# Reordering taps, last norm and final scaling in an eight-core hybrid gMLP / gated-DeltaNet step

**Profiler page.** How to read it: one execution, slowest core, us unless ns; L and a number is a source line. 1 busy time by engine, 2 the same in 40 slices (tenths; PEclk the granted TensorE clock), 3 DMA queues, 4 the chain that set the end, 5 groups by cost and what they waited for, 6 DMA issues and landing times.

```text
span 778.8 us, 16866 instructions; the slowest of 8 cores (752.0 to 778.8 us)
## 1 busy us (share of the span) xinstructions
PE 694.4 (89%) x6712; PEld 663.3 (85%) x6712; DVE 472.1 (61%) x977; ACT 417.2 (54%) x950; POOL 220.4 (28%) x365
## 2 busy tenths in 40 slices
PE   2857999899999998999898879979999999999995
PEld 2857988789898888888887868859999999999994
DVE  3674657558576774757757365488666566654442
ACT  5648594654856667572573735355644444445331
POOL 2132725027152452512735822133200000000001
PEclk9989898979999999999997979898888888888888
DMA  8702231301303022020313320153445544455521
GB/s 205 239 27 94 47 119 14 116 8 15 111 12 121 12 50 80 11 66 12 92 58 91 93 83 28 56 168 109 163 162 162 160 154 156 156 176 184 179 82 57
DMA packets 56518, 76.52 MB, mean 98 GB/s; under 512 B 39256, under 2 KB 41304, under 8 KB 54520
## 3 DMA queue, kind: packets, MB, share of 16 engines
q1 hardware_dynamic: 56440, 75.45, 31.9%
HBM read 72.02 MB, written 3.42 MB: 97 GB/s over the span
## 4 chain that ended last, share of the span: by engine, by line
PE 52%; DVE 20%; ACT 15%; issue 7%; POOL 3%; DMA 2%; DVEq 1%; ACTq 0%; SPq 0%; POOLq 0%
PE bank L1873 14%; PE bank L1875 13%; PE bank L1874 13%; DVE work L1519 8%; ACT work L1153 2%; PE bank L1992 2%; ACT x L1099 2%; DVE cin_sb L1479 2%; ACT m_sb L1263 2%; DVE work L1673 2%; DMA x<-x_tokens 2%; DVE state_p_sb L1691 1%; PE bank L2069 1%; ACT work L1183 1%; ACT x L1140 1%
## 5 line engine op out<-in xcount | busy, mean ns | idle before, releaser
L1873 PE MATMUL bank<-x,kv 128*128 128x260 f32 (+3 forms) x1048 | 327.7, 313 | 35.0 <-DVE kv L1508 14.3
L1874 PE MATMUL bank<-x,kv 128*128 128x260 f32 (+3 forms) x1048 | 316.0, 302 | 0.0
L1875 PE MATMUL bank<-x,kv 128*128 128x260 f32 (+3 forms) x1048 | 316.0, 301 | 0.0
L1873 PEld LDWEIGHTS bank<-x,kv 128*128 128x128 f32 x1048 | 216.9, 207 | 41.8 <-DVE cin_sb L1479 14.5
L1874 PEld LDWEIGHTS bank<-x,kv 128*128 128x128 f32 x1048 | 217.2, 207 | 0.4 <-issue 0.2
L1875 PEld LDWEIGHTS bank<-x,kv 128*128 128x128 f32 x1048 | 216.9, 207 | 0.0
L1519 DVE SCALAR_TENSOR_TENSOR work<-cin_sb,cols_sb,work 128x256 f32<-128x256 f32 (+1 forms) x204 | 129.2, 633 | 38.2 <-ACT work L1153 27.8
L1807 DVE TENSOR_TENSOR kv<-kv 128x1024 fp32r<-128x1024 f32 (+1 forms) x66 | 87.2, 1322 | 71.3 <-ACT kv L1384 71.2
L1384 ACT ACTIVATE kv<-kv 128x1024 fp32r<-128x1024 f32 (+1 forms) x80 | 89.4, 1118 | 34.2 <-PE bank L1875 32.5
L1153 ACT ACTIVATE work<-cin_sb,cols_sb 128x256 f32<-128x256 f32 (+1 forms) x68 | 34.7, 510 | 109.3 <-DVE cin_sb L1479 109.3
L983 POOL TENSOR_TENSOR x<-x 128x520 fp32r<-128x520 f32 (+1 forms) x28 | 36.8, 1315 | 143.8 <-ACT x L1140 143.6
(11 more groups left out here) (254 smaller groups left out, 1061.6 us busy)
## 6 DMA issues: line engine op xcount, KB each, us to landing
kv<-w_items SPq DMA_DIRECT2D x66, 512.0 KB, 4.0
kv<-w_down SPq DMA_DIRECT2D x16, 704.0 KB, 4.2
x<-x_tokens SPq DMA_DIRECT2D x8, 1024.0 KB, 9.0
x<-x_prefix SPq DMA_DIRECT2D x6, 1040.0 KB, 6.7
work<-w_kv SPq DMA_DIRECT2D x8, 512.0 KB, 9.1
x<-x_own SPq DMA_DIRECT2D x1, 1120.0 KB, 6.9
out_y<-x SPq DMA_DIRECT2D x4, 272.0 KB, 2.2
x<-x_prefix SPq DMA_DIRECT2D x4, 260.0 KB, 4.9
```

What stands on the lines that cost most here:

```text
L1873: pe.matmul(out, w_h, x_h, start=start, stop=False)
L1874: pe.matmul(out, w_h, x_l, start=False, stop=False)
L1875: return pe.matmul(out, w_l, x_h, start=False, stop=stop)
```

**Starting point.**

- time, median of 3 runs (lowest to highest): 777.09 us (772.39 to 782.2)
- the profiled execution: own time, span of its slowest core: 780.47 us, 778.8 us
- fastest core of that execution: 752.0 us
- PE busy (matmul): 694.4 us, 89%
- DVE busy: 472.1 us, 61%
- ACT busy: 417.2 us, 54%
- POOL busy: 220.4 us, 28%
- chain that ended last: PE 52%, DVE 20%, ACT 15%, issue 7%, POOL 3%

**Task.**

```
h = rms_norm(x, norm1);  p = h @ w_in                    # q, k, v, z, u_A, v_A, beta, a
q, k, v = silu(causal_conv4(q, k, v))                    # four taps per channel
# gated DeltaNet, chunk by chunk, for each head
delta = beta * v - w(k, beta, decay) @ S                 # triangular solve, then the state part
o     = q_dec @ S + attn @ delta
S     = g_last * S + k_dec^T @ delta
y_b   = rms_norm(o, gdn_norm) * silu(z)
y_a   = rms_norm(gelu(u) * (ws @ gelu(v) + bs), gmlp_norm)
x     = x + concat(y_a, y_b) @ w_o
h2    = rms_norm(x, norm2)
x     = x + (silu(h2 @ w_gate) * (h2 @ w_up)) @ w_down
y     = rms_norm(x, final_norm)
```

**Patch.** Four edits. (1) In the prefix units, the projection block that precedes the state part of the first chunk is issued with the taps held, so that on VectorE the four instructions of `solve_state` come ahead of one channel block's three taps, which follow right behind. (2) GpSimd's subtraction for a weight block of 128x1024 is issued as four instructions of 128x256. (3) Before the output projection, the norm of the last chunk moves ahead of the last gate projection, and the gate's own steps (`late_muls`) move ahead of the scaling of the first chunk and of the sample. (4) The last quarter of the final scaling, which GpSimd did beside VectorE, is done by VectorE behind the other three.

```diff
--- before.py
+++ after.py
@@ -59,6 +59,7 @@
 EARLY = 2
 STAGES = 4
 X_PARTS = 4
+W_PARTS = 4
 
 COL_N1, COL_N2, COL_NF = 0, KC, 2 * KC
 COL_CONV = 3 * KC
@@ -311,15 +312,15 @@
             f()
             add("out_norm", OWN_U, 0)
             add("out_norm", SAMPLE, 0)
+            add("out_norm", OWN_U, 1)
             f()
             add("w_split", W_O + 2)
             add("w_load", W_O + 2 + RING)
+            late_muls()
             add("out_scale", OWN_U, 0)
             add("out_scale", SAMPLE, 0)
-            late_muls()
             late_taps(4)
             add("gate_out", 0)
-            add("out_norm", OWN_U, 1)
             add("out_scale", OWN_U, 1)
             add("gate_out", 1)
             add("y_split", 1)
@@ -375,7 +376,7 @@
         add("diagonals", u)
         add("inverse_start", u)
         subs += substitution(u)
-        f()
+        held_taps()
         chain("solve_state", 0)
         late_taps(1)
         add("gates", nxt)
@@ -751,7 +752,7 @@
             o_norm_ready yb_ready z_step z_exp_ready z_under z_kept z_sigmoid u_gelu ya_ready sq_a_ready ra_ready
             y_ready y_hi_ready y_lo_ready gmlp_lo_ready w_hi_ready w_lo_ready res_loaded mix_done x1_ready x1n_ready
             x1_hi_ready x1_lo_ready sq1_ready sum_step ss1_pe ln_1 r1_ready gate_pe up_pe tg_ready silu_done
-            tu_ready act_ready act_hi_ready act_lo_ready down_pe x2_ready out_ready last_ready x2_weighted stored
+            tu_ready act_ready act_hi_ready act_lo_ready down_pe x2_ready out_ready x2_weighted stored
             ws_ready down_half""".split()
         s = {x: nc.alloc_semaphore(name=x) for x in names}
         raw_loaded = [nc.alloc_semaphore(name=f"raw_loaded{i}") for i in range(RING)]
@@ -929,7 +930,7 @@
 
             def finish():
                 for i, own in enumerate(OUT_PARTS):
-                    sp.wait_ge(*((s["out_ready"], i + 1) if i < len(OUT_PARTS) - 1 else (s["last_ready"], 1)))
+                    sp.wait_ge(s["out_ready"], i + 1)
                     sp.dma_start(d["out_y"][:, own], x1[:, own]).then_inc(s["stored"], 16)
                 sp.wait_ge(s["stored"], 16 * (3 + len(OUT_PARTS)))
                 sp.wait_ge(s["v_stored"], 16)
@@ -1033,7 +1034,10 @@
                     if i == VECTOR_LOW + 1:
                         pool.wait_ge(s["w_lo_ready"], i)
                     pool.wait_ge(s["w_hi_ready"], i + 1)
-                    pool.tensor_tensor(lo, raw_of(i), hi.bitcast(F32), ALU.subtract).then_inc(s["w_lo_ready"], 1)
+                    for part in range(W_PARTS):
+                        own = slice(part * KC * P // W_PARTS, (part + 1) * KC * P // W_PARTS)
+                        last = pool.tensor_tensor(lo[:, own], raw_of(i)[:, own], hi[:, own].bitcast(F32), ALU.subtract)
+                    last.then_inc(s["w_lo_ready"], 1)
 
             def y_split(part):
                 if part == 0:
@@ -1061,14 +1065,7 @@
                 else:
                     pool.tensor_tensor(sum_2, sum_2, sq_2[k % 2], ALU.add).then_inc(s["sum_step"], 1)
 
-            def finish():
-                pool.wait_ge(s["r1_ready"], 2)
-                pool.wait_ge(s["x2_weighted"], KC)
-                own = OUT_PARTS[-1]
-                pool.tensor_tensor(x1[:, own], x1[:, own], over_chunks(r_x[:, 0:TOK], own), ALU.mult)\
-                    .then_inc(s["last_ready"], 1)
-
-            run(dict(finish=finish, setup=setup, x_split=x_split,
+            run(dict(setup=setup, x_split=x_split,
                      sums=gates_spread, substitute=substitute, decay_mask=decay_mask, w_split=w_split, y_split=y_split, mix_split=mix_split,
                      down=down))
 
@@ -1849,7 +1846,7 @@
             def finish():
                 dve.wait_ge(s["r1_ready"], 2)
                 dve.wait_ge(s["x2_weighted"], KC)
-                for own in OUT_PARTS[:-1]:
+                for own in OUT_PARTS:
                     dve.tensor_tensor(x1[:, own], x1[:, own], over_chunks(r_x[:, 0:TOK], own), ALU.mult)\
                        .then_inc(s["out_ready"], 1)
```

**Predicted.** TensorE, busy for 89% of the span, was taken as the bound, so gains had to come from its waits. Terms 1.5 + 2.3 + 0.4 = 4.2 us, cut to 3.5 us for new waits, gave 773.6 us, range 768 to 779.5 us.

**Outcome.** The kernel now needs 1.0% less time.

The changed kernel took 768.17 us (median of 5 runs, 767.54 to 772.37) against 777.33 us of the kernel before beside it (772.39 to 784.23). The ratio is 0.990, with a 95% interval of 0.986 to 0.994: about 1% faster, some 8 us. The profiled execution took 767.88 us, and its slowest core spans 766.1 us. In the profiled execution of the kernel before, cores 4 to 7 had a lower granted clock (0.903 to 0.922) than cores 0 to 3 (0.953 to 0.958); executions like it are left out of every ratio given here, but not out of the medians.

A forecast was written before the change was run, and what follows sets the result against it.

The forecast's parts named there:

- Quartered subtractions: GpSimd's weight subtractions: cutting them gives VectorE a chance between parts and costs GpSimd some starts; counted as zero.
- Held taps: Prefix units: one set of taps, 1.52 us, moved behind the solve's state part saves 1.5 of TensorE's 7.4 us wait.
- Gate order: Before the output projection: starting VectorE's gate some 2.6 us sooner takes about 2.3 us off TensorE's 4.2 us wait.
- Tail: Final scaling: four on VectorE alone take 2.7 us, three beside GpSimd took 3.13 us; 0.4 us saved.
- The way to the slower side: Weight blocks: four starts lengthen each subtraction near 1 us, TensorE's 3.4 us wait about doubles, held taps delay VectorE; 780 us.

**Why the prediction was right about the time and wrong about the cause.**

The main cause of the gain is the quartering of GpSimd's weight subtractions. Alone it took 758.93 us against 765.7 us of the kernel before, ratio 0.9896 (0.9863 to 0.9928); the whole change without it took 764.98 us, ratio 0.9994 (0.9973 to 1.0015). The forecast was 773.6 us, 3.5 us less than before. Its direction was right, and its range, 768 to 779.5 us, held the measured 768.17 us by 0.2 us. That is in part luck: the gain was about 8 us, the edit that made it had been counted as zero, and none of the four terms measured as counted.

- **Quartered subtractions, counted as zero: the step that failed.** The prediction had read that a VectorE instruction of 128x64 took 2.00 us beside a GpSimd subtraction, and drew the use for the gate alone. The same thing stands in the own unit: three taps that take 1.59 us took 4.56 us, the second of them 2.58 us beside a 2.39 us subtraction, and an instruction of 16x4 took 2.35 us from 414.58 us on, beside a GpSimd instruction of 2.35 us from 414.56 us on. With quarters these are 2.73 us and 0.73 us. From the own unit's gates to the first step of the output projection the median core went from 170.2 us to 163.8 us with the quarters alone. The Trainium skill, "SBUF — State Buffer", section "Who interferes with whom", says that a VectorE instruction with two SBUF inputs contends with a GpSimd instruction that reads SBUF, that one in a two-port mode contends with GpSimd too, and that whichever issues first has the shared ports for the whole instruction while the other is blocked. At the weight subtractions the trace agrees: 2.35 us of VectorE beside 2.35 us of GpSimd, and 0.73 us beside a quarter of 0.74 us. Whether that small instruction of one input ran in a two-port mode no row here shows.
- **That it is the length of one hold, and not the later end of the block.** With four instructions of 16, 16, 16 and 976 elements, which end as late as even quarters (3.23 us against 3.22 us), the taps took 4.82 us, and the same stages took 168.6 us; every core took longer there (166.6 to 169.9 us) than every core with the quarters alone (159.8 to 166.0 us). That kernel still had 1.6 us over the one before. It needs no other cause: where an instruction met one of the short parts its hold was gone (16x4: 0.22 us instead of 2.35 us). How much of the 1.6 us this makes was not measured, and it is of the size by which such medians differ among kernels with whole subtractions (167.2 to 171.6 us). The timed ratio of that run, 0.9942 (0.9878 to 1.0007), does not decide by itself. With quarters for the first six blocks only, the own unit's stage fell to 48.3 us, and the stage behind it, at 117.9 us, gained nothing.
- **Held taps, counted as 1.5 us: zero.** The argument that delta stands behind the same work was right and should have been followed to its end. VectorE's delta comes behind the same work in either order, 4.48 us after the first of it before and after. TensorE's wait for the state part, 7.4 us, went; its wait for delta rose from 0.5 us to 4.1 us, and the prefix units kept their length (326.7 us before, 327.4 us with the held taps alone). That edit alone had the ratio 1.002 (0.9988 to 1.0052).
- **Gate order, counted as 2.3 us: at most 1.5 us in its own stretch, and nothing that the time can tell from zero.** Alone it took 764.01 us, ratio 0.9987 (0.9964 to 1.001). From the last state update to the output projection it took 17.4 us instead of 18.9 us, but the whole stage from the sample's gates on was no shorter (117.3 us, 116.4 us before). TensorE's wait for the split of y, which was to lose 2.3 us, stayed at 3.5 us (3.4 to 4.2 us before): the gate's 0.30 us step now met the whole subtraction and took 1.29 us. What shortened that wait was the quartering: with the quarters alone it was 1.5 to 2.8 us, with the whole change 1.9 to 2.4 us, and with the order but whole subtractions 3.5 us. Once the quarters are there, the order takes the stretch from 17.8 us to 17.3 us.
- **Tail, counted as 0.4 us: 1.1 us.** From the first final scaling to the end 7.9 us became 6.8 us, on all cores. The scalings gave 0.5 us of it (3.13 us for three beside GpSimd, 2.63 us for four alone); the rest lies behind them and was not taken apart. The kernel with this tail, held taps, the gate's order and whole subtractions had it too (6.9 us), and its time shows no gain, so 1 us is below what these runs can tell.
- **The way to the slower side, priced at 780 us.** It was that the three added starts make each block nearly 1 us longer on GpSimd and TensorE waits for it. Its sign was right: each block takes about 3 us instead of 2.4 us on GpSimd, and TensorE's wait for the low halves went from 3.4 us to 8.3 us. It was no net loss, since the stages in which it lies got shorter. With the quarters alone the longest of these waits ended 1.7 us later behind the sample's gates (23.4 us instead of 21.7 us), but 1.9 us sooner behind the own unit's gates, where the stretch begins. So part of the longer wait is a later GpSimd, and the rest is that TensorE came to it sooner.

**What to carry to other kernels.**

Where one engine holds another up, a long instruction of the one that has time can cost the busy one its whole length at a meeting: look for VectorE instructions whose time is that of the GpSimd instruction beside them, and try GpSimd's in parts where TensorE waits for what VectorE makes. The cut costs GpSimd about 0.6 us a block of 2.4 us here, which is cheap as long as little waits for its end. Then read in the new trace whether VectorE gets in between the parts: that is not so for every row of GpSimd instructions, as the next section shows. A wait that a reordering takes away is worth nothing if the engine waited for still has the same work ahead of the next thing that is waited for.

**What the runs showed of the hardware that was not expected.**

VectorE's smallest instructions were held as long as large ones: 16x4 took 2.35 us, and one of 4x63 took 2.32 us, beside whole subtractions. Between the quarters VectorE got in: its 16x4 took 0.73 us although three more quarters were queued behind on GpSimd. The three parts of 16 elements cost GpSimd nearly as much as three full cuts (3.23 us against 3.22 us for the block), so here the price is one per instruction.

Parts alone do not let VectorE in. In the prefix units GpSimd runs four instructions of 128x512, of 1.03 us each, one behind the other. On core 0 of the kernel after:

```profile
280.14 4.03 POOL L999 TENSOR_TENSOR work<-upto_sb,g_parts_sb 128x512 fp32r<-128x512 f32 x4
280.18 5.32 DVE L1516 SCALAR_TENSOR_TENSOR work<-cin_sb,cols_sb,work 128x256 f32<-128x256 f32 x3 [0.64 <-ACT work L1150]
```

The first of these three taps took 4.28 us and ended only after the fourth GpSimd instruction; the three take 1.52 us by themselves. Every core of all eight kernels has five or six such taps in the prefix units, with and without the change. Why VectorE gets in between the quarters of a subtraction and not between these four is open, and so is what these holds cost: no run changed them.
